# Two-layer hybrid decoder step: layers unrolled, the memory units first, the norm in PSUM, the next layer's set-up inside the last down stage

## The diff under test

The loop over the layers is unrolled on every engine but the one that issues the weight loads. The first loads come in another order: parameters, half of the memory, the first unit, the other half, then the rest. ScalarE and VectorE split the memory before they square it; TensorE does the first memory unit before the sum of squares, takes the low-word products of that unit last, and turns the memory's reciprocal norm after the fourth unit. Squares of tiles 1 to 7 go to PSUM banks, the root of x's square sum stays in its PSUM bank, and the normed x goes to three PSUM banks in turn instead of to the arena; its high words are made at other places among the memory units. The memory is reloaded at the first branch unit. While the last down units run, ScalarE loads the next layer's parameters and first units and makes the memory's high words, and VectorE its low words; `last_done` is gone, and the last down unit adds 2 to `unit_done`. GpSimd makes each unit's low words in two instructions of half the width.

```diff
@@ -137,7 +137,7 @@
...
 
...
 
         acc, mt = at(o_ke, 2, T), at(o_kt, 2, T)
@@ -151,8 +151,10 @@
...
+        sq = [B[2], B[3]]
+        hfp = [C[0], B[2], B[3]]
         UPB = ([C[0], C[1], A[0], A[1]], [B[2], B[3], C[0], C[1]])
-        DNB = (([B[2], B[3], C[0], C[1]], [A[0], A[1], B[0], B[1]]), ([A[0], A[1], B[2], B[3]], [C[0], C[1], B[0], B[1]]))
+        DNB = (([B[2], B[3], C[0], C[1]], [A[0], A[1], B[0], B[1]]), ([B[2], B[3], A[0], A[1]], [C[0], C[1], B[0], B[1]]))
         cvb = [B[0], B[1]]
 
         def branch_banks(mp, b):
@@ -204,15 +205,14 @@
...
+            for s in range(2):
+                sp.dma_start(raw[:, s, :], w[s]).then_inc(loaded[s], 16)
+                sp.dma_start(memraw[:, 4 * s:4 * s + 4, :], mem_in[:, 4 * s:4 * s + 4, :]).then_inc(mem0_s[s], 16)
             sp.dma_start(con[:, 0:K_MASK], consts[:, 0:K_MASK]).then_inc(mat_s, 16)
-            for j in range(2):
-                sp.dma_start(memraw[:, 4 * j:4 * j + 4, :], mem_in[:, 4 * j:4 * j + 4, :]).then_inc(mem0_s[j], 16)
-            for s in range(2):
+            for s in range(2, 4):
                 sp.dma_start(raw[:, s, :], w[s]).then_inc(loaded[s], 16)
             for j in range(2):
                 sp.dma_start(x[:, 4 * j:4 * j + 4, :], x_in[:, 4 * j:4 * j + 4, :]).then_inc(x_in_s, 16)
-            for s in range(2, 4):
-                sp.dma_start(raw[:, s, :], w[s]).then_inc(loaded[s], 16)
             sp.dma_start(con[:, K_MASK:NCON], consts[:, K_MASK:NCON]).then_inc(con_s, 16)
             sp.dma_start(fg[:, :], final_g).then_inc(fg_s, 16)
             with sp.Fori(1, DEPTH * UNITS // 4) as i:
@@ -228,19 +228,18 @@
             def lo(u, s, l, iv=0):
 
                 pool.wait_ge(hi_ready, l * UNITS + iv + u + 1)
-                pool.wait_ge(unit_done, l * UNITS + iv + u - 1)
-                pool.tensor_tensor(out=wlo[:, s % 2, :], in0=raw[:, s, :], in1=whi[:, s, :].bitcast(f32),
-                                   op=ALU.subtract).then_inc(lo_ready, 1)
-
-            with pool.Fori(0, DEPTH) as l:
+                if not (isinstance(iv, int) and l * UNITS + iv + u < 2):
+                    pool.wait_ge(unit_done, l * UNITS + iv + u - 1)
+                for c in range(2):
+                    h = slice(c * UW // 2, (c + 1) * UW // 2)
+                    i = pool.tensor_tensor(out=wlo[:, s % 2, h], in0=raw[:, s, h], in1=whi[:, s, h].bitcast(f32), op=ALU.subtract)
+                i.then_inc(lo_ready, 1)
+
+            for l in range(DEPTH):
                 pool.wait_ge(hi_ready, l * UNITS + 1)
                 pool.sem_inc(lo_ready, 1)
-                pool.wait_ge(last_done, l + 1)
-                pool.wait_ge(hi_ready, l * UNITS + 2)
-                pool.tensor_tensor(out=wlo[:, 1, :], in0=raw[:, 1, :], in1=whi[:, 1, :].bitcast(f32),
-                                   op=ALU.subtract).then_inc(lo_ready, 1)
-                lo(2, 2, l)
-                lo(3, 3, l)
+                for u in range(1, 4):
+                    lo(u, u, l)
                 with pool.Fori(1, UNITS // 4) as i:
                     for s in range(4):
                         lo(s, s, l, i * 4)
@@ -257,84 +256,108 @@
...
             def hi(u, iv=0):
                 s = u % 4
 
                 act.wait_ge(loaded[s], (l[0] * UNITS + iv + (u - s)) * 4 + 16)
-                if not (isinstance(iv, int) and iv + u < 4):
+                if u % UNITS == 0:
+                    nc.scalar.activation(par[:, :], raw[:, 0, 0:NPAR], ACT.Copy).then_inc(hi_ready, 1)
+                    return
+                if not (isinstance(iv, int) and l[0] * UNITS + iv + u < 4):
...
-            def squares(j, base):
-
-                act.wait_ge(sq_used, l[0] * 16 + base + j - 1)
-                nc.scalar.activation(sq[:, j % 2, :], x[:, j, :], ACT.Square).then_inc(sq_ready, 1)
-
-            def rms(bank, n):
+            def squares(j, n0, src):
+
+                if j >= 3:
+                    act.wait_ge(sq_used, n0 + j - 1)
+                elif n0:
+                    act.wait_ge(sq_used, n0)
+                width = src.shape[-1]
+                out = sq[(j - 1) % 2][:, 0:width] if j else sqa[:, 0:width]
+                nc.scalar.activation(out, src, ACT.Square).then_inc(sq_ready, 1)
...
+            def rms(out, bank, n):
 
                 act.wait_ge(ss_done, n)
-                nc.scalar.activation(rs[:, :], bank[:, 0:T], ACT.Sqrt, bias=zp[:, 0:1], scale=1.0 / D_MODEL).then_inc(rs_ready, 1)
-
-
+                width = out.shape[-1]
+                nc.scalar.activation(out, bank[:, 0:width], ACT.Sqrt, bias=zp[:, 0:1], scale=1.0 / D_MODEL).then_inc(rs_ready, 1)
...
+            def mem_hi(j):
+
+                nc.scalar.activation(hh[:, j, 0:MEM], memraw[:, j, :], ACT.Copy, scale=par[:, C_MN + j:C_MN + j + 1]).then_inc(mh_ready, 1)
+
+            hi(0)
+            hi(1)
+            act.wait_ge(hi_ready, 1)
+            for j in range(KT_):
+                if j % 4 == 0:
+                    act.wait_ge(mem0_s[j // 4], 16)
+                mem_hi(j)
+            hi(2)
+            for j in range(KT_):
+                squares(j, 0, memraw[:, j, :])
+            hi(3)
             act.wait_ge(prol, 2)
-            for j in range(KT_):
-                act.wait_ge(mem0_s[j // 4], 16)
-                if j >= 2:
-                    act.wait_ge(sq_used, j - 1)
-                nc.scalar.activation(sq[:, j % 2, 0:MEM], memraw[:, j, :], ACT.Square).then_inc(sq_ready, 1)
-            act.wait_ge(ss_done, 1)
-            nc.scalar.activation(rs[:, 0:MEM], B[0][:, 0:MEM], ACT.Sqrt, bias=zp[:, 0:1], scale=1.0 / D_MODEL).then_inc(rs_ready, 1)
+            rms(rs[:, 0:MEM], B[0], 1)
+            hi(4)
             act.wait_ge(x_in_s, 32)
             for j in range(4):
-                act.wait_ge(sq_used, 8 + j - 1)
-                nc.scalar.activation(sq[:, j % 2, :], x[:, j, :], ACT.Square).then_inc(sq_ready, 1)
-
-            with act.Fori(0, DEPTH) as lv:
+                squares(j, 8, x[:, j, :])
+
+            for lv in range(DEPTH):
                 l[0] = lv
-
-                act.wait_ge(loaded[0], (lv * UNITS) * 4 + 16)
-                nc.scalar.activation(par[:, :], raw[:, 0, 0:NPAR], ACT.Copy).then_inc(hi_ready, 1)
+                act_n[0] = lv * ACT_PER
+                if lv:
+                    hi(U_MK + 3)
+                for m in range(4, KT_):
+                    act.wait_ge(x_ready, lv * 24 + 16 + m + 1)
+                    squares(m, lv * 16 + 8, x[:, m, :])
+                def normed_hi(*tiles):
+
+                    for j in tiles:
...
+                        nc.scalar.activation(oh[:, j, :], hfp[j % 3][:, 0:T], ACT.Copy).then_inc(hh_ready, 1)
+
+                for u in (U_MK, U_MK + 1):
+                    done(u)
+                    hi(u + 4)
+                if lv:
+                    rms(C[1][:, 0:T], C[1], lv * 2 + 2)
+                done(U_MK + 2)
+                hi(U_MK + 6)
+                if lv:
+                    normed_hi(0, 1)
+                else:
+                    rms(C[1][:, 0:T], C[1], lv * 2 + 2)
+                done(U_MK + 3)
+                hi(U_MK + 7)
+                if lv:
+                    normed_hi(2, 3)
                 for b in range(4):
                     act.dma_start(cache[:, b, :], cache_k[lv, b]).then_inc(cache_s[b], 16)
-                hi(1)
...
-                for j in range(KT_):
-                    nc.scalar.activation(hh[:, j, 0:MEM], memraw[:, j, :], ACT.Copy, scale=par[:, C_MN + j:C_MN + j + 1]).then_inc(mh_ready, 1)
-                act.wait_ge(last_done, lv + 1)
-                hi(2)
-                for m in (4, 5):
-                    act.wait_ge(x_ready, lv * 24 + 16 + m + 1)
-                    squares(m, 8)
-                hi(3)
-                for m in (6, 7):
-                    act.wait_ge(x_ready, lv * 24 + 16 + m + 1)
-                    squares(m, 8)
-                hi(4)
-                done(U_MK)
-                hi(U_MK + 4)
-                act.wait_ge(rs_ready, 1)
-                act.wait_ge(prol, 3)
-                rms(C[1], lv * 2 + 2)
-                for u in range(U_MK + 1, U_MV):
-                    done(u)
-                    hi(u + 4)
...
-                act.wait_ge(rmt_ready, 1)
-                for u in range(U_MV, U_GA):
-                    done(u)
-                    if u == U_GA - 1:
-                        for mtile in range(2):
-                            nc.scalar.activation(memV[:, mtile, :], B[mtile][:, :], ACT.Copy, scale=rmem_t[:, 8 * mtile:8 * mtile + 1]).then_inc(memv_ready, 1)
-                    hi(u + 4)
...
-                        act.wait_ge(hf_ready, lv * 8 + j + 1)
-                        nc.scalar.activation(oh[:, j, :], hf[:, j, :], ACT.Copy).then_inc(hh_ready, 1)
+                done(U_MV)
+                hi(U_MV + 4)
+                normed_hi(*((4, 5) if lv else (0, 1)))
+                done(U_MV + 1)
+                hi(U_MV + 5)
```

(235 more changed lines are left out.)

14 lines of the change are left out of this document (6 added, 8 removed).

## The computation

```python
for i in range(DEPTH):                                   # DEPTH = 2
    mk, mv = split(rms_norm(mem_prompt, mem_norm_g[i]) @ w_mem_kv[i])        # (256, 1024) @ (1024, 1024)
    h = rms_norm(x, norm1_g[i])                          # x: 320 tokens x 1024
    gq, gk, gv, gr, ga, rq, rk, rv, rg, xq, gates = split(h @ w_in[i])
    o_gla = rms_norm(gla(gq, gk, gv, log_sigmoid(ga @ a_up + a_b) / 16, state_gla[i])) * silu(gr)
    o_ret = head_group_norm(retention(rope(rq), rope(rk), rv, state_ret[i])) * silu(rg)
    o_xa = softmax(xq @ mk.T * 128 ** -0.5) @ mv         # samples: cached keys and values
    merged = sum(sigmoid(gates + b_gate)[b] * (o[b] @ w_br[b]) for b in range(3))
    x = x + merged @ w_out[i]
    a, b = split(rms_norm(x, norm2_g[i]) @ w_up[i])      # 1024 -> 2 x 2816
    x = x + (gelu(causal_conv3(a) + conv_b) * b) @ w_down[i]                 # 2816 -> 1024
y = rms_norm(x, final_g)
```

## Baseline

| | |
|---|---|
| time, median of 3 runs | 1349.72 us (1346.84 to 1357.3) |
| the profiled execution's own time | 1356.04 us |
| its span in the profile | 1353.9 us |
| TensorE busy | 1287.6 us (95%) |
| VectorE, ScalarE, GpSimd busy | 682.9 (50%), 584.1 (43%), 711.0 us (53%) |
| granted TensorE clock, mean | 0.963 |
| chain that ended last, by engine | PE 87%, DVE 5%, issue 3%, DMA 2% |
| DMA | 191.90 MB, mean 142 GB/s |

### Profiler output for the unedited kernel

The page is one execution under the profiler, slowest core; times in us unless marked ns, Lnnn a source line. Parts: engine busy times, 40 slices in busy tenths (PEclk is TensorE's granted clock), DMA queues, the critical chain, the costliest instruction groups (busy, mean ns, idle before and its releaser), DMA issues.

```text
span 1353.9 us, 24780 instructions
## 1 busy us (share of the span) xinstructions
PE 1287.6 (95%) x8240; PEld 1225.3 (91%) x8240; DVE 682.9 (50%) x1247; ACT 584.1 (43%) x951; POOL 711.0 (53%) x298
## 2 busy tenths in 40 slices
PE   3899998999999999999969999989999999999996
PEld 2799888999999999999968988979899999999995
DVE  5534426457386654155253632376446856523534
ACT  6363323234334665244344622334335356633442
POOL 2552434345366666666655433344336666676672
PEclk9899999889899999999978999899889999999998
DMA  8434442233344444444544353233234444444451
GB/s 303 142 126 177 134 141 93 95 129 126 104 146 140 148 148 155 143 152 149 198 174 143 124 181 130 99 139 111 97 109 136 145 141 155 142 153 149 146 192 55
DMA packets 53364, 191.90 MB, mean 142 GB/s; under 512 B 6048, under 2 KB 7328, under 8 KB 52896
## 3 DMA queue, kind: packets, MB, share of 16 engines
q1 hardware_dynamic: 43632, 159.15, 35.0%
q10 hardware_dynamic: 9648, 31.60, 6.5%
HBM read 182.20 MB, written 8.53 MB: 141 GB/s over the span
## 4 chain that ended last, share of the span: by engine, by line
PE 87%; DVE 5%; issue 3%; DMA 2%; ACT 1%; POOL 1%; ACTq 0%; SPq 0%; DVEq 0%; POOLq 0%
PE bank L959 40%; PE bank L990 30%; PE bank L1003 6%; PE bank L1184 2%; DMA raw<-w 1%; PE bank L1074 1%; PE bank L1087 1%; PE bank L1173 1%; DVE arena L824 1%; DVE arena L615 1%; DMA x<-x_in 1%; POOL wlo L232 1%; PE bank L1203 1%; DVE arena L838 1%; PE bank L1207 1%
## 5 line engine op out<-in xcount | busy, mean ns | idle before, releaser
L232 POOL TENSOR_TENSOR wlo<-raw,whi 128x1024 fp32r<-128x1024 f32 x292 | 706.1, 2418 | 599.5 <-PE bank L990 347.4
L268 ACT ACTIVATE whi<-raw 128x1024 fp32r<-128x1024 f32 x294 | 310.4, 1056 | 296.2 <-PE bank L959 162.9
L990 PE MATMUL bank<-oh,whi 128*128 128x320 f32 x848 | 288.8, 341 | 19.0 <-DVE arena L755 8.9
L990 PE MATMUL bank<-ol,whi 128*128 128x320 f32 x848 | 286.3, 338 | 0.0
L990 PE MATMUL bank<-oh,wlo 128*128 128x320 f32 x848 | 285.2, 336 | 0.0
L959 PE MATMUL bank<-hh,whi 128*128 128x320 f32 x832 | 257.7, 310 | 0.5 <-DVE hl L848 0.5
L959 PE MATMUL bank<-hh,wlo 128*128 128x320 f32 x832 | 257.1, 309 | 0.0
L959 PE MATMUL bank<-hl,whi 128*128 128x320 f32 x832 | 257.1, 309 | 0.0
L990 PEld LDWEIGHTS bank<-oh,whi 128*128 128x128 f32 x848 | 168.7, 199 | 27.6 <-issue 16.6
L990 PEld LDWEIGHTS bank<-ol,whi 128*128 128x128 f32 x848 | 169.1, 199 | 3.6 <-issue 1.3
L990 PEld LDWEIGHTS bank<-oh,wlo 128*128 128x128 f32 x848 | 168.7, 199 | 3.9 <-issue 2.2
(11 more groups left out here) (192 smaller groups left out, 1803.8 us busy)
## 6 DMA issues: line engine op xcount, KB each, us to landing
raw<-w SPq DMA_DIRECT2D x296, 512.0 KB, 3.3
arena<-cache_k ACTq DMA_DIRECT2D x16, 512.0 KB, 5.5
arena<-cache_v ACTq DMA_DIRECT2D x16, 512.0 KB, 4.1
arena<-st_in ACTq DMA_DIRECT2D x8, 512.0 KB, 4.9
sst_out<-arena ACTq DMA_DIRECT2D x8, 512.0 KB, 2.7
arena<-mem_in ACTq DMA_DIRECT2D x2, 1024.0 KB, 6.3
con<-consts SPq DMA_DIRECT2D x1, 1288.0 KB, 13.4
x<-x_in SPq DMA_DIRECT2D x2, 640.0 KB, 9.7
```

Of the source, the lines that this page charges most:

```text
L232: pool.tensor_tensor(out=wlo[:, s % 2, :], in0=raw[:, s, :], in1=whi[:, s, :].bitcast(f32), op=ALU.subtract).then_inc(lo_ready, 1)
L268: nc.scalar.activation(whi[:, s, :], raw[:, s, :], ACT.Copy).then_inc(hi_ready, 1)
L990: r = MM(o, a, b[:, k, 0:n], start=k == 0 and i == 0, stop=k == KT_ - 1 and i == 2, skip_group_check=True)
```

## A guess before measuring

TensorE, busy 95% of the span, was taken to bound the kernel. Opening 12.5, seam 13 and 3.5, and 1 more sum to 30 us off 1349.7, giving 1320 us, range 1311 to 1332.

## Timing with the edit

New time over old: 0.975, so faster.

| | before | after |
|---|---|---|
| time, median | 1350.51 us (4 runs, 1346.84 to 1357.3) | 1316.22 us (4 runs, 1313.2 to 1318.94) |
| ratio, 95% interval | | 0.975 [0.972, 0.978] |
| span of the profiled execution | 1353.9 us | 1317.1 us |
| TensorE busy | 1287.6 us (95%) | 1273.7 us (97%) |
| VectorE, ScalarE, GpSimd busy | 682.9, 584.1, 711.0 us | 641.3, 578.5, 762.4 us |

What follows compares the result with a forecast made beforehand.

Steps and rivals of the forecast that it cites:

- The two places: The opening and the seam between the layers, where TensorE idles or runs slowly; the change can only win there.
- The opening: Program start: memory and first unit land before the norm, so the second memory unit starts at 19 us; 12 to 13 us.
- The seam, first part: Last down matmuls to second memory unit: memory words made during the last down units cut 16.9 us to 3.5; saves 13.
- The seam, second part: Rest of the seam, where TensorE idles at a lowered clock: continuous work and an earlier norm return 2 to 5 us.
- The bodies and the end: Rest of each layer has the same matmuls, unrolling only removes a jump, and the end is about unchanged.
- a last term of 1 us: The final 1 in the sum of 30 us, given no place or reason of its own.
- The way to the other side: Halved low words make TensorE wait and unrolled code stalls the fetch: 30 us lost, about 1351 us; chance slower 0.01.
- The feared stall of the unrolled code: Part of the way to the other side: unrolled code stalls the instruction fetch; no size of its own.

## Looking back

### Why the prediction was right

The time was forecast at 1320 us and is 1316.2. The two places were right, the sizes nearly so, and the reasons only in part. That the total came so near is partly luck: two terms were too large by 0.6 and 1.4 us and one too small by 3.5, and 6.3 us came from where next to nothing was forecast.

The main cause of the gain is that TensorE waits less at the seam between the layers and in the opening, and keeps its clock at the seam. In the profiled executions its idle time fell from 14.3 to 2.2 us in the seam and from 24.9 to 14.8 us in the opening, and in the seam the granted clock, 0.69 to 0.93 before, is 1.00. From the last down unit of layer 1 to the successor of the first unit behind the norm of layer 2 it is 48.5 us before and 29.9 after; from the start of the program to the same point of layer 1 it is 63.4 and 51.5. These 30.5 us are most of the 36.8 between the two profiled spans.

- **The opening.** Forecast: 12 to 13 us, because the first memory unit no longer stands behind the memory norm and its transposition, with the first matmul at 8 us and the second unit at 19. Measured: 11.0 us at the second unit and 11.9 by the end of the opening, the first matmul at 9.75 and the second unit at 20.91. The step that was mis-sized is the first unit: it was to end at 14 to 15 and ended at 19.0, as VectorE's eight low words took 6.9 us from 9.72 on. The reason held in part. With the memory's squares and their sum put back ahead of the first unit, and all else as changed, the kernel took 1315.5 us and the second unit began at 21.7, so that half of the norm cost nearly nothing. The root, the reciprocal and their turning on TensorE were not put back; before, the turning ended at 19.65 us, just ahead of the first matmul. What the forecast left out is x's squares. ScalarE made them from 13.84 us on and loaded a table before it copied the parameters at 17.47 and split the memory at 19.15, and later TensorE waited 3.58 us for their sum between the first and the second unit.
- **The seam, first part.** Forecast: 13 us, by making the memory's high and low words during the last down units. Measured: 11.6 us, from 16.9 to 5.3. It was put down to the split alone, and the unrolling was said only to remove a jump. That step failed, and two smaller ones with it: the first memory unit was to take 3.5 us and takes 5.3, with 2.2 us of waits for GpSimd's low words, and the wait for the sum of x's squares was not counted. With the layers unrolled and nothing else, TensorE's wait of 7.4 us at the top of layer 2 fell to 0.5 us, VectorE's gap of 4.8 us went, and the kernel took 1342.7 us beside 1350.0, ratio 0.9948 [0.9922, 0.9974]. With the split alone moved back behind the last down unit the changed kernel took 1323.2 us (the ratios' intervals overlap, but all four runs are slower) and this part 9.9 us. So of the 11.6 us the unrolling has 4.2, added first, and the split 4.6, taken away last. The 2.8 us between them come with the sum of x's squares, for which TensorE waited 3.5 us ahead of the second memory unit before and 3.6 us in the unrolled kernel; in the changed kernel it stands behind that unit and does not wait. No run moved it alone. The row that pointed to the jump was there before: TensorE's first matmul of layer 2 waited for its own sequencer, not for a tile, though high words were being written from 676.9 us on.
- **The seam, second part.** Forecast: 2 to 5 us from continuous work and an earlier norm. Measured: 7.0 us, 5.7 of them in the unit behind the norm; this term was too small. The larger part of it is the move to PSUM, for which the forecast had no term. With the root and the normed x put back in SBUF the changed kernel took 1322.1 us (again with overlapping intervals), the seam 35.3 us and the opening 2.4 us more, since VectorE's instructions of the norm took 1.58 us beside GpSimd's instead of 0.5. This second part then took 29.9 us, beside 31.6 before and 24.6 in the changed kernel, so an earlier norm and continuous work, without the PSUM inputs, won 1.7 of the 7.0.
- **The bodies and the end.** Forecast: no change; the sum has a last term of 1 us without a reason. In the profiled executions the bodies are 6.3 us shorter, which is why the spans differ by 36.8 us. The halved low words do not explain it: alone in the kernel before they gave 1349.9 us, ratio 0.9985 [0.9958, 1.0012]. Taken back in the changed kernel they gave 1319.3 us, 3 us above it by the medians of four runs each, with an interval that covers the changed kernel's. The bodies took 606 to 616 us in all runs, 609.3 and 615.9 us in the two layers of one execution with the same matmuls, at granted clocks of 0.98 and 0.97. Whether the unrolling takes something from them could not be told from this: alone it gave 7.3 us by the medians and 3.7 us in the seam, and its interval, 3.5 to 10.5 us, holds both.
- **The way to the other side.** The halves cost GpSimd 51 us of busy time, 711 to 762 us, with no effect on the time that these runs resolve. The feared stall of the unrolled code does not show: in the first layer's body of the changed kernel TensorE's waits without a visible cause add up to 0.5 us.

The page "SBUF — State Buffer" of the Trainium skill, under "Who interferes with whom", says that a VectorE instruction with two SBUF inputs contends with a GpSimd instruction that reads SBUF, and that one with at most one such input, outside VectorE's two-port modes, does not; the 1.58 us and the 0.49 us agree.

### What to carry to other kernels

Look at the row between the last instruction of a loop's body and the first of the next pass on every engine: a wait put down to the engine's own sequencer, with its inputs ready, can be the loop's, as the 7.4 us were here, and unrolling alone tells, before any work is moved. Where VectorE and GpSimd work side by side on a chain that TensorE waits for, put one input of each VectorE instruction in PSUM; shorter GpSimd instructions without that bought nothing here. Look also for a short piece of TensorE's work whose input another engine makes late, as the sum of squares here: it holds the unit behind it, and may stand one unit later. And ask what stands ahead of the first unit's inputs on the engine that makes them, not only which work comes first in the program.

### What the runs showed of the hardware that was not expected

- The jump back to the start of the layer loop held TensorE for 7.4 us and VectorE for 4.8 us; with the halved low words in the looped kernel TensorE's wait was 7.8 us again, and in the unrolled one 0.5 us.
- A VectorE subtraction of 128x320 fp32 with both inputs in SBUF took 0.48 us with GpSimd idle, 1.59 us beside GpSimd instructions of 128x512 and 2.66 us beside those of 128x1024. With one input in PSUM it took 0.49 us beside a working GpSimd.
- The same 3947 matmuls of a layer were busy between 602 and 609 us in one execution, by the granted clock. Differences of some microseconds between single profiles are not to be read as effects of a change.
